# Up's pieces (0,0) and (1,0) of a streaming-encoder layer multiplied in high and low parts instead of whole

### Which function is being tuned?

```python
merged = g_conv * y_conv + g_attn * y_attn + g_mem * y_mem
x = x + jnp.einsum("bsd,de->bse", merged, w_o[l])

h = rms_norm(x, norm_ffn[l])
up = causal_dwconv(jnp.einsum("bsd,df->bsf", h, w_up[l]), ffn_conv_w[l], ffn_conv_b[l])
gt, val = jnp.split(up, 2, axis=-1)
x = x + jnp.einsum("bsf,fd->bsd", jax.nn.silu(gt) * val, w_down[l])
```

### What was edited?

The two pieces are no longer whole: they join the list of split pieces, and `project` takes the place of `project_whole`. TensorE waits for the fifth split of gained tokens instead of for their taking. VectorE's two calls around the residuals have a lead of 2 pieces where they had 4; ScalarE's calls are unchanged in the text, but the pieces that they count past now include the two.

```diff
 def whole(piece):
 
-    return (piece[0] in ("q", "kv") or (piece[0] == "up" and piece[1] < 2 and piece[-1] == 0)
+    return (piece[0] in ("q", "kv")
             or (piece[0] == "down" and DOWN[piece[-1]][0][0] >= WHOLE_ROWS))
...
-            wait_taken(pe, ("gain", 7))
-            project_whole(("up", 0), m_f, parts=(0,))
+            pe.wait_ge(gain_split, 5)
+            project(("up", 0), m_hi, m_lo, parts=(0,))
             turn_x2(1)
-            project_whole(("up", 1), m_f, parts=(0,))
+            project(("up", 1), m_hi, m_lo, parts=(0,))
             pe.wait_ge(gain_split, 6)
             project(("up", 0), m_hi, m_lo, parts=(1,))
             project(("up", 1), m_hi, m_lo, parts=(1,))
...
-            split_past("wo", 1, "piece", 1, lead=4)
+            split_past("wo", 1, "piece", 1, lead=2)
             add_residual(0)
             take_gained(7)
             take_gained_lo(7)
             add_residual(1)
-            split_past("up", 0, "piece", 0, lead=4)
+            split_past("up", 0, "piece", 0, lead=2)
             take_gained(8)
             take_gained_lo(8)
             dve.wait_ge(squares, 6)
```

### What did one profiled run look like?

The page is one execution under the profiler, slowest core; times in us unless marked ns, Lnnn a source line. Parts: engine busy times, 40 slices in busy tenths (PEclk is TensorE's granted clock), DMA queues, the critical chain, the costliest instruction groups (busy, mean ns, idle before and its releaser), DMA issues.

```text
span 246.8 us, 2995 instructions; the slowest of 8 cores (245.3 to 246.8 us)
## 1 busy us (share of the span) xinstructions
PE 231.5 (94%) x1080; PEld 144.9 (59%) x1080; DVE 206.1 (84%) x208; ACT 180.9 (73%) x254; POOL 38.2 (15%) x44
## 2 busy tenths in 40 slices
PE   0499999999999999999999999999999999999893
PEld 0336687776666467656666664466666656578640
DVE  0314969995799999998889998798999999999934
ACT  2214792948997979998678676869999999999400
POOL 0001211002012000000000000400033444438500
PEclk9999999999999999999999999999999999999999
DMA  6999999999999999899999999999999999999701
GB/s 164 226 374 329 332 332 324 354 339 333 348 347 339 347 329 325 270 341 295 324 320 345 356 348 336 323 405 328 328 339 351 344 333 324 348 347 291 262 0 43
DMA packets 12296, 76.76 MB, mean 311 GB/s; under 512 B 1422, under 2 KB 1784, under 8 KB 3834
## 3 DMA queue, kind: packets, MB, share of 16 engines
q1 hardware_dynamic: 11760, 75.44, 90.9%
q10 hardware_dynamic: 522, 1.14, 1.9%
HBM read 76.04 MB, written 0.27 MB: 309 GB/s over the span
## 4 chain that ended last, share of the span: by engine, by line
PE 57%; DVE 31%; issue 4%; DMA 4%; ACT 3%; SPq 0%; ACTq 0%
DVE stage_lo L997 22%; PE bank L476 13%; PE bank L478 13%; PE bank L477 13%; PE bank L489 6%; DMA stage<-w_q_dram 4%; PE bank L513 3%; PE bank L560 3%; DVE up_t L1284 2%; DVE taps L1272 2%; PE bank L701 2%; DVE taps L1278 1%; ACT w_hi L731 1%; PE bank L627 1%; PE bank L585 1%
## 5 line engine op out<-in xcount | busy, mean ns | idle before, releaser
L997 DVE TENSOR_TENSOR stage_lo<-stage,w_hi 128x2048 fp32r<-128x2048 f32 (+1 forms) x65 | 146.0, 2259 | 8.9 <-ACT w_hi L731 8.6
L731 ACT ACTIVATE w_hi<-stage 128x2048 fp32r<-128x2048 f32 (+1 forms) x65 | 120.7, 1880 | 9.1 <-DMA stage<-w_mq_dram 4.4
L476 PE MATMUL bank<-w_hi,h_hi 128*66 128x512 f32 (+1 forms) x192 | 77.2, 402 | 0.0
L477 PE MATMUL bank<-stage_lo,h_hi 128*66 128x512 f32 (+1 forms) x192 | 75.6, 394 | 0.0
L478 PE MATMUL bank<-w_hi,h_lo 128*66 128x512 f32 (+1 forms) x192 | 75.6, 394 | 0.0
L478 PEld LDWEIGHTS bank<-w_hi,h_lo 128*66 128x66 f32 (+1 forms) x192 | 26.2, 137 | 18.2
L476 PEld LDWEIGHTS bank<-w_hi,h_hi 128*66 128x66 f32 (+1 forms) x192 | 26.4, 138 | 16.0 <-issue 0.7
L477 PEld LDWEIGHTS bank<-stage_lo,h_hi 128*66 128x66 f32 (+1 forms) x192 | 26.3, 137 | 15.6 <-issue 0.3
L934 POOL TENSOR_TENSOR stat<-stat,neg_half 128x2 f32<-128x2 f32 (+3 forms) x7 | 9.2, 1318 | 140.4 <-DVE stat L1030 140.4
L960 POOL TENSOR_TENSOR act<-up_t 128x128 f32<-128x128 f32 x11 | 14.6, 1330 | 46.6 <-ACT up_t L903 46.6
L749 ACT ACTIVATE tok<-bank,stat 66x512 f32<-66x512 f32 x14 | 9.6, 687 | 13.3 <-PE bank L489 7.3
(11 more groups left out here) (128 smaller groups left out, 226.0 us busy)
## 6 DMA issues: line engine op xcount, KB each, us to landing
stage<-w_up_dram SPq DMA_DIRECT2D x22, 1024.0 KB, 10.4
stage<-w_gate_dram SPq DMA_DIRECT2D x12, 1024.0 KB, 13.3
stage<-w_down_dram SPq DMA_DIRECT2D x8, 1024.0 KB, 13.1
stage<-w_conv_dram SPq DMA_DIRECT2D x6, 1024.0 KB, 28.8
stage<-w_branch_dram SPq DMA_DIRECT2D x6, 1024.0 KB, 7.6
stage<-w_o_dram SPq DMA_DIRECT2D x4, 1024.0 KB, 8.9
stage<-w_q_dram SPq DMA_DIRECT2D x4, 512.0 KB, 11.5
stage<-w_mk_dram SPq DMA_DIRECT2D x2, 1024.0 KB, 19.9
```

The source lines that it names most:

```text
L476: nc.tensor.matmul(dst, x_hi, hi, start=first, stop=False)
L477: nc.tensor.matmul(dst, x_hi, lo, start=False, stop=False)
L731: nc.scalar.activation(w_hi[:, s % SPLIT_SLOTS, 0:WIDTH[PIECES[n]]], staged(n), ACT.Copy).then_inc(hi_ready, 1)
L997: nc.vector.tensor_tensor(stage_lo[:, n % STAGE_SLOTS, part], staged(n), w_hi[:, s % SPLIT_SLOTS, part].bitcast(f32), ALU.subtract).then_i ...
```

### How long did it take before?

| | |
|---|---|
| time, median of 3 runs | 249.66 us (249.25 to 250.31) |
| the profiled execution | 248.69 us; span of its slowest core 246.8 us |
| granted TensorE clock | 0.996 to 1.0 on the 8 cores |
| TensorE matmuls busy | 231.5 us (94%) |
| VectorE busy | 206.1 us (84%) |
| ScalarE busy | 180.9 us (73%) |
| GpSimd busy | 38.2 us (15%) |
| DMA | 76.76 MB, mean 311 GB/s |
| L997, VectorE, subtractions of the splits | 65 in 146.0 us, mean 2259 ns |
| L731, ScalarE, copies of the splits | 65 in 120.7 us, mean 1880 ns |
| L489, TensorE, matmuls of whole pieces | 32, mean 644 ns |
| chain that ended last, by engine | PE 57%, DVE 31%, issue 4%, DMA 4%, ACT 3% |

### What happened to the run time?

Change in run time: +1.3%.

The kernel takes 252.68 us with the change (median of 5 runs, 252.35 to 252.97) against 249.34 us before on the same chip: ratio 1.0127, 95% interval 1.0102 to 1.0152, so about 3.2 us slower (the two medians lie 3.3 us apart). The profiled execution took 252.67 us, its slowest core 250.8 us.

A forecast was written before the change was run, and what follows sets the result against it. The prediction took VectorE's unbroken row of split subtractions to set the end: 4.6 us added less 2.5 us of idle time filled leaves 2.1 us, and 249.66 + 2.1 was given as 251.7 us, range 250.0 to 253.0 us.

The forecast's parts named there:

- The chain: VectorE's split subtractions, unbroken from 174.8 us to 236.1 us and then the last matmuls, set the end; TensorE's saving doesn't.
- Two subtractions less the idle time: On VectorE, two more subtractions of 2.29 us, 4.6 us, less 2.5 us at most of idle time, leave 2.1 us.
- the four idle times: VectorE's waits between 150 us and 175 us, 0.75, 0.44, 1.03 and 0.29 us; all fillable, 2.5 us at most.
- the 0.75 us before the second gain: VectorE's idle time there; nearly all was to go because TensorE reaches that transpose earlier.
- the 0.44, 1.03 and 0.29 us: VectorE's idle time for the root, 0.44 us, and for ScalarE's copies, 1.03 and 0.29 us; all can be filled.
- The scale: For the first up chunk, behind three subtractions instead of one: near 163.7 us, against 160.3 us.
- the 1 us forecast: TensorE's wait at its transpose for the first up chunk's scale: under 1 us, adding nothing further.
- The step that failed: The 2.1 us left reach the end in full, as VectorE's chain has no idle row from 175 us on.
- The other side: VectorE's lead of several pieces eats the delay, TensorE's work sets the end: 248.5 us; faster by over 0.5%: chance 0.07.
- TensorE's 1.1 us: TensorE's saving on both pieces: 2.9 us for a split piece against 3.43 us whole; not on the final chain.

### Why was the prediction right, and where it was short?

The change makes the kernel 3.2 us slower (ratio 1.0127, 1.0102 to 1.0152). The main cause: VectorE, whose subtractions follow one another without a gap to the end, gets two more of them behind the first residual add. These by themselves cost 1.6 us at the end (by the ratio of the run named below, 1.0042, it is 1.0 us, with an interval of 0.3 to 1.8 us). By standing later VectorE also meets GpSimd's operations in costlier places, which costs another 1.3 to 1.9 us over the up and down phases: with GpSimd put back to its old place and every subtraction left, the last add for the output came 95.8 us behind the first residual add, against 97.1 to 97.7 us with the change and 94.2 us before.

**The chain.** The prediction said that VectorE's unbroken row of subtractions sets the end and TensorE's saving doesn't. It held: the last subtraction ended 2.9 to 3.5 us later after the first residual add than before, and the last add for the output came later by just as much.

**Two subtractions less the idle time.** The prediction took 4.6 us of new work, 2.5 us of idle time to fill, and 2.1 us left (249.66 + 2.1 is 251.8 us, where it wrote 251.7). Where VectorE multiplies the older taps of chunk 1 it was 26.16 us behind its first residual add instead of 24.13 us: 2.03 us on every core. That this is so near 2.1 us is partly luck. The last of the four idle times, 0.29 us, lies behind that point and was filled too, so of the lag 1.6 us was left, as the run with GpSimd in its old place shows at the end. The sum came out too high mainly because a subtraction in a row of several takes 2.20 us from start to start, not the 2.29 us of its own row, and because a fifth wait was filled that the prediction didn't count, 0.2 us for a copy of ScalarE within a row of three subtractions (6.90 us before, 6.69 us after). Of the 0.75 us before the second gain 0.28 us stayed; the 0.44, 1.03 and 0.29 us were filled. The scale was made at 163.7 us into the span (its operation ends at 164.25 us, less 0.59 us by which this trace's first residual add starts later), as was forecast, and TensorE waited 0.64 us at its transpose, under the 1 us forecast.

**The step that failed** is what follows upon it: the 2.1 us left were added to the time as they stood, with no further term, because VectorE has no idle time behind 175 us. That took VectorE's operations behind that point to last as long as before. They didn't: a chunk took 6.30 us instead of 5.98 us. With GpSimd's product held back by a wait to its old place against VectorE, and all subtractions left as the change has them, the last add came 95.8 us behind the first residual add instead of 97.1 to 97.7 us, and the kernel's ratio to before was 1.0042. With the kernel before left as it is and GpSimd's product held to the bad place, it rose to 96.4 from 94.2 us, ratio 1.0068. So the term that was missing is the meeting with GpSimd, 1.3 to 1.9 us. Its sign was in the trace before: of VectorE's two additions of 128 x 256 in a chunk, the one at line 1284 took 0.68 us and the one at line 1278 0.41 us, a difference that the shape doesn't explain. The time, 252.68 us, still lay in the range (250.0 to 253.0 us), near its upper end, and in part because the other term was some 0.5 us too high.

**Which subtractions cost.** The prediction counted two more and left open which. The two that are new are free where they stand: with these cut to 8 columns VectorE waited 3.30 us for the output projection instead, and the ratio stayed at 1.0113. With the same cut and VectorE's leads at 4 pieces as before the change, so that the second halves of chunks 0 and 1 are again subtracted in that wait, the ratio was 0.9955. Room in a wait is spent once, and it had been spent.

**The other side.** The strongest way to a faster kernel was that VectorE's lead takes the delay in and TensorE's 1.1 us shows. Both halves exist, but not here. With no more full subtractions behind the first residual add than before, and TensorE's saving kept, the kernel was 1.1 us quicker than before (0.2 to 2.0 us by the interval), which agrees with the 1.1 us forecast. And the lag was taken in once GpSimd's operations were cut to 4 columns: the two versions then had ratios of 0.9941 and 0.9964, since VectorE then does a chunk in 5.67 us. With GpSimd's full operations there is no such room. Whether any order of VectorE's operations keeps TensorE's saving without the loss, with all subtractions made in full, was not tried; nor was the change with the leads left at 4.

### What carries over to other kernels?

When an engine is the one without idle time, a piece of work put in a wait is only free if nothing else filled that wait; count the operations behind the wait, not those in it. Where VectorE and GpSimd both work on SBUF, a shift of one against the other changes the durations themselves: look for the same shape with two durations in the trace before, and lay the two timelines side by side. In this kernel the good place for GpSimd's row of three was one in which only the first goes in ahead of a VectorE operation with two SBUF inputs, and the other two run beside one that reads PSUM.

### What did the runs show of the hardware?

- A GpSimd operation of 0.46 us (128 x 128) that goes in between two VectorE operations with two SBUF inputs lengthens the second by 0.27 us (0.41 to 0.68 us), not by its own length; beside the copy of 0.37 us a subtraction took 0.09 us longer (2.37 for 2.28 us).
- A GpSimd operation that is held up is booked as busy: 0.46 us of work is shown as 2.39 us, and the engine's total rose from 38.2 to 53.1 us with the same instructions. In the kernel before with the bad place it rose to 58.2 us.
- Such a meeting can lock in. In the kernel after (core 0) the releases of GpSimd by ScalarE are 5.81 us apart from 191 to 214 us, while VectorE's chunk takes 6.30 us, so the two slide against each other by 0.5 us in a chunk; and yet 6.26 to 6.36 us stayed for seven or eight chunks on all cores. Read from the rows, not tried by itself: GpSimd's queued product comes in at the end of the subtraction that is running, wherever in it the release falls (it is shown as 0.70, 1.19, 1.68 and 2.17 us in four successive chunks). From 214 us on the releases are 6.27 us apart, as ScalarE waits for VectorE's addition, and the extra time lies in both subtractions of a chunk (2.51 to 2.55 us each for 2.28 us), with the same sum.
